# The next block's q and the sample's output product ahead of the output products, and the fourth block's rows turned in the third's gates

## What was changed

- Block 1's two q projections and their copies on ScalarE move from the head of block 1 to the end of block 0, ahead of block 0's output product. Block 2 and block 3 keep theirs at their heads.
- The sample's output product moves from the gates of block 3 to the end of block 3, ahead of that block's output product. Its residual, square, inverse root and norm move with it, and its residual row has a buffer (`xpr[0]`) and semaphores of its own.
- The turning of block 3's four row tiles moves forward: the first two are squared and scaled at the end of block 1, the last two are squared in block 2 behind the q copies; all four are turned and copied among the gate projections of block 2, and no longer among its scores and convolutions.
- The issue order of the row loads on the sync queue is not changed.

The hunks that are left out declare two semaphores, turn three more `if nxt:` in the programs into `if b == 1:`, and change one semaphore of a store.

```diff
--- before.py
+++ after.py
...
@@ -266,8 +267,9 @@
 
         def x_res(k):
 
-            n = NO[k]
-            return stg[:, n % 4, :], d_res[n % 4], 16 * (n // 4 + 1)
+            if k[0] == S:
+                return xpr[0][:], d_res_s, 16
+            return stg[:, k[1], :], d_res[k[1]], 16 * (k[0] + 1)
 
         def w_loaded(i):
 
@@ -622,16 +624,19 @@
                     project(b, "ab", 0)
                 if b != 1:
                     project(b, "gb", 1)
+                    if b == 2:
+                        transposes(*nxt[0])
                     project(b, "ab", 1)
                 if b - 1 in GROUP:
                     heads_s(GROUP[b - 1] + 1)
+                if b == 2:
+                    transposes(*nxt[1])
                 if b != 1:
                     project(b, "gb", 2)
                     project(b, "ab", 2)
-                if b == 3:
-                    out_proj(S, (0,))
-                project(b, "q", 0)
-                project(b, "q", 1)
+                if b != 1:
+                    project(b, "q", 0)
+                    project(b, "q", 1)
                 if b == SB + 1:
                     conv_s()
                 project(b, "zx", 0)
@@ -641,9 +646,13 @@
                 if b == SB + 1:
                     ln_stats_s()
                 project(b, "zb", 0)
+                if b == 2:
+                    transposes(*nxt[2])
                 project(b, "zb", 1)
                 if b == SB + 1:
                     ln_spread_s()
+                if b == 2:
+                    transposes(*nxt[3])
                 project(b, "zb", 2)
                 if b == 0:
                     for t in range(3):
@@ -675,7 +684,7 @@
                 project(b, "v", 0)
                 turn_p(b, 1)
                 scores(b, 3)
-                if nxt:
+                if b == 1:
                     transposes(*nxt[0])
                 project(b, "za", 0)
                 if g0 is not None:
...
@@ -714,6 +723,11 @@
 
                     project(3, "gb", 0)
                     project(3, "ab", 0)
+                if b == 0:
+                    project(1, "q", 0)
+                    project(1, "q", 1)
+                if b == 3:
+                    out_proj(S, (0,))
                 out_proj(b, (0, 1))
                 if g0 is not None:
                     turn_p_s(g0 + 1)
@@ -928,14 +942,17 @@
                         tanh(b, j)
                     if b == 0 and j < 2:
                         cast_w(4 + j)
-                if b == 3:
-                    out_square(S, 0)
                 if b == 0:
                     square_x("s", 0, 0)
-                for k in nxt[:2]:
-                    square_x(*k)
-                copy_q(b, 0)
-                copy_q(b, 1)
+                if b == 1:
+                    for k in nxt[:2]:
+                        square_x(*k)
+                if b != 1:
+                    copy_q(b, 0)
+                    copy_q(b, 1)
+                if b == 2:
+                    for k in nxt[2:]:
+                        square_x(*k)
                 if b == SB + 1:
                     conv_out_s()
                 gate_x(b, 0)
@@ -983,10 +1000,17 @@
                 gate_a(b, 2)
                 ln_silu(b, 1)
                 ln_silu(b, 2)
+                if b == 0:
+                    copy_q(1, 0)
+                    copy_q(1, 1)
                 if b == SB:
                     gates_s()
+                    for k in NEXT[2][:2]:
+                        square_x(*k)
                 if b == 2:
                     tanh(3, 0)
+                if b == 3:
+                    out_square(S, 0)
                 for t in range(4):
                     out_square(b, t)
 
@@ -1281,9 +1305,8 @@
                         cast_w(7 + j)
                     if j == 1 and b - 1 in GROUP:
                         attn_out_s(GROUP[b - 1] + 1)
-                if b == 3:
-                    out_resid(S, 0)
-                    out_norm(S, 0)
+                    if b == 2 and j < 2:
+                        copy_h(*nxt[j])
                 if b == 0:
                     scale_x("s", 0, 0)
                     cast_w(9)
@@ -1316,7 +1339,7 @@
                         on.wait_ge(c_mem, mt + 1)
                         dve.tensor_copy(out=V[:, mt, :], in_=bank_of("mkv", mt)[:, 256:512]).then_inc(v_mem, 1)
                 else:
-                    for k in nxt[:2]:
+                    for k in nxt[2:] if b == 2 else nxt[:2]:
                         scale_x(*k)
                 if b == SB:
                     conv_in_s()
@@ -1324,9 +1347,11 @@
                     y_bf16_s()
                     on.wait_ge(*full("s_lnst"))
                     ln_var(lnt_s, v_s, bank_of("s_lnst")[:, 0:2].rearrange("p (t w) -> p t w", w=2))
+                    copy_h(*nxt[2])
                     on.wait_ge(g_lnrs, 1)
                     ln_nb(lnt_s, v_s)
                     ln_elem_s()
+                    copy_h(*nxt[3])
                 if g0 is not None:
                     score_max_s(g0)
                 score_max(b, 0)
...
@@ -1390,8 +1415,12 @@
                 out_b(b, 2)
                 if b == SB:
                     conv_a_s()
+                if b == 3:
+                    out_resid(S, 0)
                 for t in range(4):
                     out_resid(b, t)
+                    if (b, t) == (3, 0):
+                        out_norm(S, 0)
                     if (b, t) == (2, 0):
                         glu(3, 0)
                     if t:
@@ -1401,6 +1430,9 @@
                 if g0 is not None:
                     mask_o_s(g0 + 1)
                 out_norm(b, 3)
+                if b == 1:
+                    for k in NEXT[2][:2]:
+                        scale_x(*k)
 
 
         def pool_program(pool):
@@ -1479,9 +1511,8 @@
                         load_wa(i)
                     pool.dma_start(out=wout[:], in_=w_out[:, :, :], max_dma_last_dim=4096).then_inc(d_wout, 16)
                 if b == 3:
-                    out_round(S)
                     pool.dma_start(out=o_sb_old[:, :, :], in_=scb_rows[:, 8:30, :]).then_inc(d_small[4], 16)
-                for k in nxt[:2]:
+                for k in nxt[2:] if b == 2 else nxt[:2]:
                     rsqrt_x(*k)
                 if b == SB + 1:
                     on.wait_ge(v_s, DVE_S["lnvar"])
@@ -1489,15 +1520,17 @@
                 if g0 is not None:
                     on.wait_ge(*full("s_sc", g0))
                     load_kv(g0 + 1, 0)
-                if nxt:
+                if b == 1:
                     rsqrt_x(*nxt[2])
                 if g0 is not None:
                     on.wait_ge(*full("s_pv", g0))
                     load_kv(g0 + 1, 1)
                 on.wait_ge(v_lnvar, b + 1)
                 rsqrt(lnt[:, :, 2], lnt[:, :, 1], 1.0, 4, g_lnr)
-                if nxt:
+                if b == 1:
                     rsqrt_x(*nxt[3])
+                    for k in NEXT[2][:2]:
+                        rsqrt_x(*k)
                 if b == 0:
                     on.wait_ge(*full("mkt", 1))
                     on.wait_ge(d_wout, 16)
@@ -1505,6 +1538,8 @@
                     pool.dma_start(out=ubuf_s, in_=scb[:, :, :], max_dma_last_dim=4096).then_inc(d_scb, 16)
                     load_kv(0, 0)
                     load_kv(0, 1)
+                if b == 3:
+                    out_round(S)
                 out_round(b)
                 if b == 1:
 
@@ -1540,10 +1575,12 @@
             def load_res(b, t):
                 n = NO[b, t]
                 x, s, v = x_res((b, t))
-                if n < 4:
+                if b == S:
+                    on.wait_ge(v_xh, NP["p", 3, 3] + 1)
+                elif n < 4:
                     on.wait_ge(*w_cast(12 + n))
                 else:
-                    on.wait_ge(d_y[n % 4], 16 * (n // 4))
+                    on.wait_ge(d_y[t], 16 * b)
                 src = xs[:, :] if b == S else xp[b * 512 + t * 128:b * 512 + (t + 1) * 128, :]
                 sp.dma_start(out=x, in_=src).then_inc(s, 16)
 
...
@@ -1578,14 +1615,13 @@
             for b in range(4):
                 if b:
                     if b == 3:
-                        store_y(b - 1, 0)
                         load_res(S, 0)
                     if b != 1:
                         for j in range(3):
                             u_out(sp, on, b, j)
                     u_in(sp, on, b)
 
-                    for t in range(1 if b == 3 else 0, 4):
+                    for t in range(4):
                         store_y(b - 1, t)
                     if b == 1:
                         for j in range(3):
@@ -1593,8 +1629,6 @@
                 for k in NEXT[b][2:]:
                     load_x(*k)
                 for t in range(4):
-                    if (b, t) == (3, 3):
-                        store_y(S, 0)
                     load_res(b, t)
                 for k in NEXT[b + 1][:2] if b < 3 else []:
                     load_x(*k)
@@ -1606,14 +1640,16 @@
```

(9 more changed lines are left out.)

## The computation

```python
def mixer_layer(x, ctx_a, ctx_b, mk, mv, g_norm, w_in, ..., w_out):
    h = rmsnorm(x, g_norm)
    proj = h @ w_in                    # 1024 -> 3200 columns
    ...
    bg_a, cg_a, v_a, z_a, a_b, g_b, z_b, q_x, z_x = parts
    conv_a, new_ctx_a = causal_dwconv(ctx_a, cg_a * v_a, w_conv_a, b_conv_a)      # 3 taps
    out_a = bg_a * conv_a * jax.nn.silu(z_a)
    u_b = a_b * jax.nn.sigmoid(g_b)
    conv_b, new_ctx_b = causal_dwconv(ctx_b, u_b, w_conv_b, b_conv_b)             # 31 taps
    out_b = jax.nn.silu(layernorm(conv_b, ln_g, ln_b)) * jax.nn.silu(z_b)
    q = q_x.reshape(bsz, slen, N_XHEADS, XHEAD_DIM)
    out_x = cross_attn(q, mk, mv) * jax.nn.silu(z_x)                              # 256 memory tokens
    mixed = jnp.concatenate([out_a, out_b, out_x], axis=-1)
    return x + mixed @ w_out, new_ctx_a, new_ctx_b
...
# for the prompt (8 x 2048 x 1024) and the sample (128 x 8 x 1024); then y = rmsnorm(y, g_final)
```

## The kernel as it stood

| what | value |
|---|---|
| median of 3 executions | 373.84 us |
| the 3 executions | 374.03, 370.13, 373.84 us |
| span of the profiled execution, slowest core | 364.7 us (cores: 360.4 to 364.7) |
| granted TensorE clock, median of the cores of die 0 and die 1 | 0.979 and 0.978 |
| TensorE matmuls busy | 323.1 us (89%) |
| VectorE busy | 239.7 us (66%) |
| ScalarE busy | 162.8 us (45%) |
| GpSimd busy | 58.9 us (16%) |
| DMA, both ways | 59.75 MB, 191 GB/s of HBM traffic over the span |

### Its profile

The page is one execution under the profiler, slowest core; times in us unless marked ns, Lnnn a source line. Parts: engine busy times, 40 slices in busy tenths (PEclk is TensorE's granted clock), DMA queues, the critical chain, the costliest instruction groups (busy, mean ns, idle before and its releaser), DMA issues.

```text
span 364.7 us, 7327 instructions; the slowest of 8 cores (360.4 to 364.7 us)
## 1 busy us (share of the span) xinstructions
PE 323.1 (89%) x2416; PEld 164.0 (45%) x2416; DVE 239.7 (66%) x467; ACT 162.8 (45%) x350; POOL 58.9 (16%) x112
## 2 busy tenths in 40 slices
PE   0399998759997999999999999999799999999791
PEld 0264584424543444455754454454344444454340
DVE  0545497363798574899997425798957722788864
ACT  2563534293321267954404346962602335941231
POOL 3254134000102140021003131012001110001011
PEclk9999999998999899999999999999989999999987
DMA  6999999999969789993001999991001279610014
GB/s 173 268 342 308 286 312 185 183 197 170 147 157 285 132 171 229 232 294 120 2 8 33 201 154 245 281 295 36 0 3 62 84 140 320 229 38 0 2 58 173
DMA packets 27636, 59.75 MB, mean 164 GB/s; under 512 B 3280, under 2 KB 13664, under 8 KB 27584
## 3 DMA queue, kind: packets, MB, share of 16 engines
q1 hardware_dynamic: 21456, 47.73, 46.8%
q0 software_dynamic: 5280, 10.87, 17.9%
q10 hardware_dynamic: 864, 0.69, 0.7%
HBM read 57.38 MB, written 12.34 MB: 191 GB/s over the span
## 4 chain that ended last, share of the span: by engine, by line
PE 67%; DVE 10%; DMA 10%; issue 6%; SPq 2%; ACT 2%; DVEq 1%; POOL 0%; POOLq 0%; ACTq 0%
PE pb L430 38%; PE pb L515 15%; DMA u<-ud 8%; PE pb L440 4%; DMA xpr<-xp 3%; SPq L405 2%; PE pb L460 2%; PE pb L541 2%; DVE acc L1115 2%; PE pb L417 2%; DVE yy L1146 1%; DVE u L1152 1%; DVE hT L1029 1%; PE pb L471 1%; PE pb L451 1%
## 5 line engine op out<-in xcount | busy, mean ns | idle before, releaser
L430 PE MATMUL pb<-hT,win 128*128 128x512 bf16 (+1 forms) x832 | 184.8, 376 | 3.4 <-DVE hT L1029 2.9
L430 PEld LDWEIGHTS pb<-hT,win 128*128 128x128 bf16 x832 | 80.1, 100 | 94.0 <-issue 13.9
L515 PE MATMUL pb<-wout,u 128*128 128x512 bf16 x256 | 60.5, 395 | 3.9 <-DVE u L1122 3.3
L846 ACT ACTIVATE yq<-stg 128x1024 bf16<-128x1024 f32 x17 | 18.0, 1057 | 60.6 <-DVE stg L1175 60.5
L515 PEld LDWEIGHTS pb<-wout,u 128*128 128x128 bf16 x256 | 25.6, 101 | 37.2 <-issue 11.2
L1175 DVE TENSOR_TENSOR stg<-stg,pb 128x512 f32<-128x512 f32 x34 | 22.7, 685 | 18.2 <-PE pb L515 18.2
L815 ACT ACTIVATE p<-pb,nmx 128x256 bf16<-128x256 f32 x64 | 29.9, 506 | 4.2 <-DVE nmx L1060 4.2
L1060 DVE TENSOR_REDUCE nmx<-pb 128x2 f32<-128x512 f32 x32 | 20.6, 686 | 16.1 <-PE pb L451 16.1
L1166 DVE SCALAR_TENSOR_TENSOR stg<-stg,rs,gfin 128x1024 f32<-128x1024 f32 (+1 forms) x18 | 21.9, 1223 | 8.6 <-POOL rs L1415 8.3
L440 PE MATMUL pb<-u,w 128*32 128x512 bf16 x384 | 24.1, 395 | 3.8 <-DMA u<-ud 3.8
L1412 POOL TENSOR_SCALAR rs<-ss 128x1 f32<-128x1 f32 x17 | 4.3, 254 | 117.5 <-ACT yq L846 114.5
(11 more groups left out here) (152 smaller groups left out, 381.5 us busy)
## 6 DMA issues: line engine op xcount, KB each, us to landing
stg<-xp SPq DMA_DIRECT2D x16, 512.0 KB, 10.2
yp<-stg SPq DMA_DIRECT2D x15, 512.0 KB, 9.6
stg<-w_in SPq DMA_DIRECT2D x13, 512.0 KB, 11.6
xpr<-xp SPq DMA_DIRECT2D x12, 512.0 KB, 12.0
u<-ud SPq DMA_DIRECT2D x36, 135.0 KB, 5.8
win<-w_in POOLq DMA_DIRECT2D x3, 1024.0 KB, 21.6
stg<-w_mem SPq DMA_DIRECT2D x4, 512.0 KB, 14.2
wout<-w_out POOLq DMA_DIRECT2D x1, 2048.0 KB, 39.8
```

Of the source, the lines that this page charges most:

```text
L430: i = pe.matmul(p[:, cols], lhsT=win[:, c, k, :], rhs=hT[b % 2][:, k, cols], start=(k == 0), stop=(k == 7))
L515: i = pe.matmul(banks[t, half][:], lhsT=o[:, k, t * 128:(t + 1) * 128], rhs=wout[:, k, half * 512:(half + 1) * 512], start=(k == 0), stop= ...
L846: act.activation(out=yq[2], in_=x_res((b, t))[0], func=AF.Square, accum_out=ss2[:, n % 4:n % 4 + 1]).then_inc(c_sq2, 1)
```

## Measured

The edit cost 5.5% of the run time.

| kernel | median | executions | ratio to the kernel before |
|---|---|---|---|
| before | 373.93 us | 370.13 to 374.97 | |
| changed | 392.46 us | 389.19 to 395.23 | 1.0551 (95%: 1.0428 to 1.0674) |

The change makes the kernel 5.5% slower; the medians lie 18.5 us apart, which is 5.0%. The ratios in this document leave out the slow executions (those in which the cores of one die were granted a lower clock, or that took over 1.5% more than the fastest), and the medians and ranges of times do not. The page of the changed kernel, slowest core (core 7), in its first parts: busy time, and the busy tenths and the granted clock in 40 slices of 9.8 us.

A forecast was written before the change was run, and what follows sets the result against it. TensorE, busy 89% of the span, was taken to bound the kernel. The terms summed as 373.8 + 23 - 6.5 = 390 us, or 388 with loads landing some 2 us sooner; range 380 to 395 us.

The forecast's parts named there:

- The main step: Block 2: ScalarE stands for two late row loads until about 237.5 us, so TensorE stalls about 22 us at ln_stats_s.
- the low clock behind the stall: Block 2, behind the wait for ln_stats_s: matmuls start at a lower clock, about 1 us more.
- block 2's gaps: Late block 2: TensorE idles 2.6 of 38 us, then 1.8 of 8 us; turning block 3's rows earlier wins about 4 us.
- The failed step: Block 0's end: block 1's two q projections, about 3.5 us of matmuls, go into TensorE's gap and win about 2.5 us.
- block 3's end: The sample's product fills a 1.9 us gap, but its residual and norm, about 2.6 us, stand in the tail: about 0.
- the sooner loads: Block 2: block 3's last two row loads land some 2 us sooner, making the forecast 388 us instead of 390.

## Review

### Why the prediction was right, and where its terms were off

388 us was forecast, with a range of 380 to 395 us; 392.46 us was measured, with a ratio of 1.055 to the kernel before. The main cause is one wait: in block 2 the last two row tiles of block 3 are squared on ScalarE before the sync queue has issued their loads, and TensorE stood 23.9 us for what ScalarE does behind these squares.

**The main step, right: two row loads are asked for 11 us before they are issued.** The prediction said that ScalarE would stand at the squares of block 3's last two row tiles, because these loads stay behind the twelve u loads and four stores on the sync queue, and the u loads wait for the sample's convolution; and that TensorE would then stand about 22 us at ln_stats_s, the sums for the sample's layer norm, which need the convolution output that ScalarE copies behind the squares. (From the prediction's own times, 241.5 and 218.5 us, it is 23 us, and the sum would be 391 us.) The trace shows ScalarE ready at 220.3 us, the issue at 231.3 us and the first square at 244.8 us. TensorE waited 23.9 us in the mean of eight cores (21.9 to 25.8). This is the cause of the slowdown: with the issue of these two loads moved ahead of the GLU stores and u loads, and nothing else, the changed kernel took 365.56 us and the wait was 0.4 us or less; with the early turning alone in the kernel before, it took 396.06 us (ratio 1.0576) with a wait of 22.2 to 27.2 us. Of the 24.5 us that ScalarE stood, 11.0 were spent ahead of the issue, and the rest on the landing, 13.3 us after the issue. The prediction took 2 us off its sum for loads that land sooner than the 15.2 to 15.7 us of before; the two loads landed 1 to 2 us sooner, but 237.5 us, the end of ScalarE's wait, already had that in it.

The Trainium skill states in "DMA: Bandwidth & Descriptors", section "Anatomy of one DMA — SWDGE (gpsimd) path", that DMA engines do not wait on semaphores, and that a wait is done by the issuing sequencer before dispatch. By that rule all that stands behind the wait for the convolution stands with it. The trace agrees: the sync queue went on at 221.34 us, right behind the sample's convolution, which ran from 219.51 to 221.20 us.

**Mis-sized: the low clock behind the stall.** About 1 us was forecast. Behind the 25.8 us in which TensorE did nothing on core 7, the granted clock was 0.70 from 250.5 to 260.0 us; the eight matmuls behind ln_stats_s took 3.4 us from their start to that of the next work, against 1.7 at full clock, the next eight transposes 0.85 against 0.45, and the eight matmuls behind those 2.3 against 1.7: 2.7 us together. "TensorE: Matmul & The Clock Gate" in the Trainium skill, section "Part 1: The HAM clock gate (the "warmup" mystery)", names two clocks, 1.2 GHz when idle or cold and 2.4 GHz when busy; 3.4 against 1.7 us are just these two.

**Nearly right: block 2's gaps.** About 4 us were to be won by turning block 3's rows earlier. The stall and the low clock cost 25.8 + 2.7 = 28.5 us on core 7, and the block grew by 22.5 us, so 6.0 us were won. Core 7 had the longest block 2 before, though: by the means of the eight cores the block grew by 22.1 us with a stall of 23.9, which with the same 2.7 us leaves 4.5 us won, and with the two loads issued early, and so without the stall, the block took 3.2 us less than before. The wait for `hT` of 2.3 us and the slow matmuls behind it at the block's end are gone, and on core 7 so are some 2.6 us of waits for u loads, which had long landed by then.

**The failed step: block 0's gain was counted as kept.** The prediction put 2.5 us of gain at block 0's end, where block 1's two q projections, moved there, fill a gap, and the stage gained 2.5 us (23.1 to 20.6 without q's own 3.5). But it put block 1 at nothing and did not follow the queue on. In block 1, q had been 3.5 us of work that hid transfers. Without it VectorE's copy of block 2's first turned tile into `hT` met three writes of the sample's u rows (its GLU output), which read the same buffer and landed 19 us after their issue, behind the u loads and 2 MB of stores. Before, the copy had little to spare: the last write had landed 0.1 to 1.8 us ahead of it on five cores and 6.4 to 6.7 us on two, and on core 3 the copy waited 1.1 us. In the changed kernel TensorE waited 3.9 us on core 7 at block 1's ln_stats (2.2 to 5.7 us on the eight), at a granted clock of 0.68 behind it, and the block lost 6.9 us in all (6.0 in the mean of the cores). With q alone moved, the kernel before took 376.04 us, ratio 1.0120 (1.0036 to 1.0205), with this wait on seven cores. With the writes issued ahead of the stores as well, they landed in 6.7 us on the slowest core, no core waited at ln_stats, and the ratio was 0.9977 (0.9938 to 1.0015). The gain of block 0's end was still not kept: the loads of block 2's rows were the next to be late, and TensorE waited 0.8 to 3.1 us on seven cores for ScalarE, which had stood for one of them.

**The other miss, in the other direction: block 3's end.** 0 was forecast for the sample's output product ahead of the block's own: a gap of 1.9 us filled, paid back by the sample's residual and norm in the tail. The block gained 4.1 us on core 7 (3.6 in the mean of the cores). The gap held not only its 1.9 us but, on six of the eight cores, a low clock behind it (45 matmuls in 11.56 us instead of 9.8), and the tail did not grow (7.5 us before and after): the sample's residual and norm were done at 377.1 us, 6.2 us ahead of TensorE's last matmul. The row that the prediction read ended at 346 us, at a clock of 1.00; on the same core the clock was 0.72 from 346 to 352 us.

**The sum.** The terms summed to 16.5 us slower, 390 us, and 388 was named for the sooner loads. On core 7 the stages from block 0's end on grew by 26.3 - 3.5 = 22.8 us: 5.5 more by the stall and its clock (28.5 against 23), 6.9 more by block 1, 2.0 less by block 2's gaps, 4.1 less by block 3. The medians differ by 18.5 us. That 388 us came within 1.2% of the measured time is in part luck: two terms missed by 5.5 and 6.9 us one way (the second, block 1's, was put at nothing) and two by 2.0 and 4.1 us the other way.

### What to carry to other kernels

When a consumer is moved forward, look at the issue of its load and not only at its buffer: here two loads stood behind a wait for the very stage that the consumer now preceded, and moving two lines on the sync queue turned 5.5% slower into 1.4% faster (0.5 to 2.3%). Work that is taken out of a stage to fill a gap elsewhere was also cover for that stage's transfers; follow the next copies that wait for a write, and see how long each had to spare.

### What the runs showed of the hardware that was not expected

- Where a small write stands among large ones set its latency: with q alone moved, the three writes of the sample's u rows (153 KB each) landed in 12.7 to 19.9 us behind the four stores of 512 KB, and in 2.8 to 8.7 us when they were issued ahead of them (all eight cores). In the changed kernel the 512 KB loads of the rows took 11.4 to 14.6 us behind twelve u loads and four stores, and 8.7 to 9.3 us (core 2) ahead of them. In the Trainium skill, "DMA: Bandwidth & Descriptors", section "Two DMAs through the same engine are not ordered", says that within one queue of an engine descriptors start in order, which agrees with these figures.
- A short gap can cost as much again by the clock as by the wait. At block 3's end in the kernel before, all eight cores have TensorE stand 1.6 to 1.7 us and then 0.2 to 0.6 us. On core 7 (the first row) the 45 matmuls behind took 11.56 us, at a granted clock of 0.71 from 344.2 to 350.0 us; on core 3 (the second row), in the same execution, they took 9.87 us at a clock of 1.00. Six cores had the low clock and two had not, and the runs do not say what decides it.

```profile
345.44 11.56 PE L515 MATMUL pb<-wout,u 128*128 128x512 bf16 x45 [0.23 <-DVE u L1152]
```

```profile
347.10 9.87 PE L515 MATMUL pb<-wout,u 128*128 128x512 bf16 x45 [0.23 <-DVE u L1152]
```

- Left open: moving the loads of block 2's rows ahead of the stores too, which is the wait that was left in block 1 once the sample's writes had been moved, was not tried. By the means of the eight cores q at block 0's end wins 2.8 us and block 1 loses 2.3 of them; the one core without that wait lost none. That the wait is the cause is read from the traces and not shown by a run.
